# Two fused models on one core: the token lengths applied later, five short stages of the first model made one, readout joined to projection, one modulation moved beside the combination of expert rows

### Which function is being tuned?

```python
def delta_inputs(qkv, ba, conv_w, a_log, dt_bias):
    qkv = silu(depthwise_conv_seq(qkv, conv_w))
    q = l2norm(qkv[..., :DN_QK].reshape(bsz, n, DN_HEADS, DN_DK)) * (DN_DK ** -0.5)
    k = l2norm(qkv[..., DN_QK:2 * DN_QK].reshape(bsz, n, DN_HEADS, DN_DK))
    v = ...
    beta = sigmoid(ba[:, :, :, 0])
    g = -exp(a_log) * softplus(ba[:, :, :, 1] + dt_bias)
    return q, k, v, beta, g

def gated_head_norm(o, z, norm_g):
    on = o * rsqrt(mean(o * o, axis=-1) + EPS) * norm_g
    return on * silu(z)

x = x + gt1 * (heads_x @ w_out[l])
x = x + gt2 * moe_ffn(...)                       # a sum of six weighted expert rows a token, and the shared one
x = rmsnorm(x, g_final)
mod_x, mod_c = silu(c) @ mod_w[0] + mod_b[0], silu(c_ctx) @ mod_w[0] + mod_b[0]   # second model, 1024 -> 3072
h_x = rmsnorm_2(x, norm_g[0]) * (1.0 + sc_x) + sh_x
```

### What was edited?

`qk_norm`, `turn_back` and `delta_gates` become one phase, `between`. Queries and keys stay unscaled; the reciprocal lengths are a 128x48 tile with tokens on the partitions (48 matmuls of one column each) and go into the gates, into the mask step of `delta_blocks` and into the readout. Six of the eight weight blocks, their bias and the store of the gate rows move to `combine`; there the expert rows have two buffers in place of four, and the context is loaded at the end. `delta_readout` becomes the beginning of `output_projection`. Between the lines shown, the gate steps on DVE are those of `delta_gates`.

```diff
-        self.ring = buf("mod_ring", [P, RING, KD, WCH])
+        self.ring = buf("mod_ring", [P, min(RING, self.N), KD, WCH]) if ring is None else ring
...
+def between(K, I, vecs, C, Ktok, Vtok, ba, G):
+    N, W = 2 * H1, NT * H1
...
+        sources = [C[:, H1 + n, :] for n in range(2 * H1)]
+        into = [Ktok[:, h, :, :] for h in range(H1)] + [Vtok[:, h, :, :] for h in range(H1)]
...
             for n, src in enumerate(sources):
...
+                for lo, hi, bank, turned, out in ((0, 4, 0, S["turned_a"], S["out_a"]), (4, NT, 1, S["turned_b"], S["out_b"])):
                     if n >= 2:
                         pe.wait_ge(out, n - 1)
                     for j in range(lo, hi):
...
+                        tr = pe.transpose(K.bank[2 * (n % 2) + bank][:, (j - lo) * P:(j - lo + 1) * P],
                                           src[:, j * P:(j + 1) * P], K.ident)
                     tr.then_inc(turned, 1)
+            for f in range(N):
+                pe.wait_ge(S["sq_done"], f + 1)
+                for j in range(NT):
+                    mm = pe.matmul(NORM_BANK[:, f * NT + j:f * NT + j + 1], sq[:, f, j * P:(j + 1) * P], K.ones[:, 0:1],
+                                   start=True, stop=True)
+            mm.then_inc(S["sum_done"], 1)
+            pe.wait_ge(S["d_step"], 6)
+            for d in range(2):
+                gd = g[:, d, :, :].rearrange("p j h -> p (j h)")
+                pe.matmul(GATE_BANK[:, d * W:(d + 1) * W], K.inc[d], gd, start=True, stop=True)
+                mm = pe.matmul(GATE_BANK[:, (2 + d) * W:(3 + d) * W], K.ones, gd, start=True, stop=True)
+            mm.then_inc(S["sums"], 1)
+            M.part(pe, 0)
+            M.part(pe, 1)
+            M.sum(pe, 0)
+            M.sum(pe, 1)
+            pe.wait_ge(S["sel_set"], 1)
+            pe.wait_ge(S["m_row"], M.N)
+            pe.wait_ge(S["out_a"], N)
+            pe.wait_ge(S["out_b"], N)
+            for h in range(2):
+                pe.matmul(K.bank[h][:, :], sel[:, 0, :], M.row[0:2, h * 512:(h + 1) * 512], start=True, stop=True)\
+                    .then_inc(S["wide_mm"], 1)
         @block.scalar
         def _(act):
...
+            def square(f):
+                if f >= 1:
+                    act.wait_ge(S["sq_done"], f)
+                act.activation(sq[:, f, :], C[:, f, :], ACT.Square).then_inc(S["sq_done"], 1)
+            def turned(n):
                 act.wait_ge(S["turned_a"], n + 1)
...
+                act.activation(into[n][:, 0:4, :], K.bank[2 * (n % 2)][:, :].rearrange("p (j n) -> p j n", n=P),
                                ACT.Copy).then_inc(S["out_a"], 1)
+            for f in range(N):
+                square(f)
+                turned(f)
+            act.wait_ge(S["par_in"], 32)
+            step(act.activation(ea[:, :, :], par[:, 0, :, :], ACT.Exp))
+            act.wait_ge(S["d_step"], 2)
+            step(act.activation(r[:, :, :, :], a[:, :, :, :], ACT.Abs))
+            step(act.activation(r[:, :, :, :], r[:, :, :, :], ACT.Exp, scale=-1.0))
+            step(act.activation(t[:, :, :, :], r[:, :, :, :], ACT.Ln, bias=K.one[:, :]))
+            step(act.activation(r[:, :, :, :], t[:, :, :, :], ACT.Copy))
+            act.wait_ge(S["sum_done"], 1)
+            act.activation(ln[:, :, :], NORM_BANK[:, 0:N * NT].rearrange("p (f j) -> p f j", j=NT), ACT.Sqrt,
+                           bias=K.eps[:, :]).then_inc(S["len_done"], 1)
+            act.wait_ge(S["d_step"], 9)
+            step(act.activation(G["egc"][:, :, :, :], G["cumg"][:, :, :, :], ACT.Exp))
+            step(act.activation(G["egl"][:, :, :, :], gl[:, :, :, :], ACT.Exp))
+            act.wait_ge(S["d_step"], 10)
+            step(act.activation(G["ekd"][:, :, :, :], t[:, :, :, :], ACT.Exp))
+            for d in range(2):
+                step(act.activation(G["beta"][:, d, :, :], ba[:, :, d * 8:d * 8 + 4], ACT.Sigmoid))
+            M.evac(act, 0)
+            M.evac(act, 1)
+            M.to_row(act, 0)
+            M.to_row(act, 1)
+            for h in range(2):
+                act.wait_ge(S["wide_mm"], h + 1)
+                act.activation(K.gate[:, 1, h * 512:(h + 1) * 512], K.bank[h][:, :], ACT.Copy).then_inc(S["wide_out"], 1)
         @block.vector
         def _(dve):
...
+            turned(0)
+            turned(1)
...
+            for n in range(2, N):
+                turned(n)
...
+            dve.wait_ge(S["len_done"], 1)
+            dve.reciprocal(nk[:, :, :], ln[:, :, :]).then_inc(S["inv_done"], 1)
+            dve.wait_ge(S["inv_done"], 1)
+            dve.tensor_copy(G["nk"][:, :, :], by_tile(H1)).then_inc(S["scaled"], 1)
+            dve.tensor_scalar(G["nq"][:, :, :], by_tile(0), DK ** -0.5, None, ALU.mult).then_inc(S["scaled"], 1)
+            dve.wait_ge(S["a_step"], 10)
+            dve.tensor_tensor(G["bn"][:, :, :, :], G["beta"][:, :, :, :], both, ALU.mult).then_inc(S["scaled"], 1)
+            dve.tensor_tensor(G["ekd"][:, :, :, :], G["ekd"][:, :, :, :], both, ALU.mult).then_inc(S["scaled"], 1)
+            dve.wait_ge(S["scaled"], 4)
+            dve.tensor_tensor(G["egc"][:, :, :, :], G["egc"][:, :, :, :], G["bn"][:, :, :, :], ALU.mult).then_inc(S["scaled"], 1)
+            dve.wait_ge(S["scaled"], 5)
...
-                pool.tensor_tensor(Db[:, d], K.ident4, wide("beta", d, j), ALU.mult).then_inc(S["diag"], 1)
+                pool.tensor_tensor(Db[:, d], K.ident4, wide("bn", d, j), ALU.mult).then_inc(S["diag"], 1)
...
-                    pool.tensor_tensor(G["egc"][:, :, :, :], G["egc"][:, :, :, :], G["beta"][:, :, :, :], ALU.mult)\
-                        .then_inc(S["scaled"], 1)
...
-                    dve.tensor_tensor(Em[:, d], Em[:, d], K.incl4[d], ALU.mult).then_inc(S["em_in"], 1)
+                    for h in range(H1):
+                        ins = dve.scalar_tensor_tensor(out=Em[:, d, h, :], in0=Em[:, d, h, :], scalar=G["nk"][:, j, h:h + 1],
+                                                       in1=K.incl4[d][:, h, :], op0=ALU.mult, op1=ALU.mult)
+                    ins.then_inc(S["em_in"], 1)
...
+def output_projection(K, srcT, w, gates, tiles, first_col, delta=None):
...
+        if delta:
+            O, nq, free = delta
+            sq = free[:, :, :, :].rearrange("p h j n -> p (h j n)")[:, 0:JX * H1 * DK].rearrange("p (j n) -> p j n", j=JX)
+            st = c.enter_context(sbuf(nc, "dr_stats", [P, 3, JX * H1], F32))
+            flat = lambda t: t[:, JC:NT, :].rearrange("p j h -> p (j h)")
+            @block.scalar
+            def _(act):
+                act.activation(sq[:, :, :], O[:, :, :], ACT.Square).then_inc(S["sq_done"], 1)
+                act.wait_ge(S["v_step"], 3)
+                act.activation(st[:, 1, :], st[:, 0, :], ACT.Sqrt, bias=K.eps[:, :], scale=1.0 / DK).then_inc(S["rms_done"], 1)
         @block.tensor
         def _(pe):
+            if delta:
+                pe.wait_ge(S["v_step"], 6)
+                for h in range(H1):
+                    for j in range(JX):
+                        tr = pe.transpose(K.bank[4 + h][:, j * P:(j + 1) * P], O[:, j, h * DK:(h + 1) * DK], K.ident)
+                    tr.then_inc(S["turned"], 1)
+                pe.wait_ge(S["head_out"], H1)
             for u, (n, j) in enumerate(units):
                 pe.wait_ge(w_in[n], 16)
...
         @block.vector
         def _(dve):
+            if delta:
+                step = Chain(dve, S["v_step"])
+                heads = lambda t: t[:, :, :].rearrange("p j (h n) -> p (j h) n", n=DK)
+                dve.wait_ge(S["sq_done"], 1)
+                step(dve.tensor_reduce(st[:, 0, :], heads(sq), AX.X, ALU.add))
+                for _ in range(2):
+                    step(dve.tensor_tensor(st[:, 0, :], st[:, 0, :], flat(nq), ALU.mult))
+                dve.wait_ge(S["rms_done"], 1)
+                step(dve.reciprocal(st[:, 2, :], st[:, 1, :]))
+                step(dve.tensor_tensor(st[:, 2, :], st[:, 2, :], flat(nq), ALU.mult))
+                step(dve.tensor_tensor(heads(O), heads(O), st[:, 2, :].unsqueeze(2).broadcast_to([P, JX * H1, DK]), ALU.mult))
+                g = K.colA[:, WHERE_A["dn_norm_g"]:WHERE_A["dn_norm_g"] + 1]
+                for h in range(H1):
+                    dve.wait_ge(S["turned"], h + 1)
+                    dve.scalar_tensor_tensor(out=srcT[:, h, :], in0=K.bank[4 + h][:, :], scalar=g, in1=srcT[:, h, :],
+                                             op0=ALU.mult, op1=ALU.mult).then_inc(S["head_out"], 1)
             for u, (n, j) in enumerate(units):
...
+def combine(K, I, acc, ys, w_of, spare, mods, gate_rows):
+        vec, silu = buf("mod_vec", [P, 4, KD]), buf("mod_silu", [P, KD, 64])
+        rows = spare[:, 0:2 * TOP_K * D].rearrange("p (s k n) -> p s k n", s=2, k=TOP_K)
+        ring = spare[:, 2 * TOP_K * D:2 * TOP_K * D + RING * KD * WCH].rearrange("p (r k n) -> p r k n", r=RING, k=KD)
+        M = Stream(K, S, buf, [(silu, I["mod_w_2"][0], I["mod_b_2"][0], n) for n in range(6)], (4, 5), ring)
+        rows_in = (S["in0"], S["in1"])
```

(174 more changed lines are left out.)

85 lines of the change are left out of this document (7 added, 78 removed).

### What did one profiled run look like?

How to read it: one execution, slowest core, us unless ns; L and a number is a source line. 1 busy time by engine, 2 the same in 40 slices (tenths; PEclk the granted TensorE clock), 3 DMA queues, 4 the chain that set the end, 5 groups by cost and what they waited for, 6 DMA issues and landing times. The chain is left out here.

```text
span 3194.7 us, 48818 instructions
## 1 busy us (share of the span) xinstructions
PE 2564.8 (80%) x19483; PEld 1492.1 (47%) x19483; DVE 1431.8 (45%) x2790; ACT 705.3 (22%) x1324; POOL 498.9 (16%) x462
## 2 busy tenths in 40 slices
PE   5998872877859999995189999778888496989987
PEld 2553241873524444442045565367777143545543
DVE  1551658442511111112688787845554562034442
ACT  2110331011101111110225431112222112134430
POOL 0000123310121111110000000021111220024540
PEclk8999886888779999998599999989999797989998
DMA  5211620010559999995326545244432822011002
GB/s 193 86 54 56 242 74 18 19 35 27 173 210 377 392 423 408 400 389 235 97 84 162 155 136 183 78 109 110 116 103 73 332 106 88 5 34 22 12 4 82
DMA packets 328982, 471.36 MB, mean 148 GB/s; under 512 B 151503, under 2 KB 225155, under 8 KB 304053
## 3 DMA queue, kind: packets, MB, share of 16 engines
q1 hardware_dynamic: 297317, 367.51, 33.6%
q10 hardware_dynamic: 17568, 75.51, 5.9%
q0 software_dynamic: 13872, 25.21, 2.1%
HBM read 413.68 MB, written 76.60 MB: 153 GB/s over the span
## 5 line engine op out<-in xcount | busy, mean ns | idle before, releaser
L1857 PE MATMUL psum<-ex_w,hT 128*64 128x512 f32 (+1 forms) x1104 | 328.7, 615 | 26.1 <-DMA ex_w<-in_exp_w_up 24.4
L1857 PEld LDWEIGHTS psum<-ex_w,hT 128*64 128x64 f32 (+1 forms) x1104 | 125.0, 158 | 224.0 <-issue 221.7
L3760 POOL TENSOR_SCALAR at_p<-at_p,at_stats 128x768 f32<-128x768 f32 x64 | 140.3, 2203 | 270.1 <-DVE at_stats L3778 270.1
L537 PE MATMUL psum<-hT,weights 128*128 128x512 f32 x384 | 166.8, 592 | 0.0
L1873 PE MATMUL psum<-ex_w,slot_act_t 128*64 128x512 f32 (+1 forms) x552 | 163.4, 597 | 1.4 <-DVE slot_act_t L2093 1.4
L2093 DVE COPY slot_act_t<-psum 128x256 f32<-128x256 f32 x45 | 19.1, 425 | 324.0 <-PE psum L1865 324.0
L482 PE MATMUL psum<-const,norm_xn 128*128 128x128 f32 x176 | 31.3, 342 | 123.8 <-DVE norm_xn L457 123.8
L1842 POOL DMA_INDIRECT scratch_ys<-slot_out,slot_row x45 | 45.6, 1014 | 463.6 <-issue 399.1
L2971 PE MATMUL psum<-rs_r_ident,rs_b 64*32 64x96 f32 x1536 | 89.4, 259 | 32.6 <-DVE rs_k_ident L3107 20.2
L537 PEld LDWEIGHTS psum<-hT,weights 128*128 128x128 f32 x384 | 73.0, 190 | 86.7 <-issue 86.1
L235 PE MATMUL psum<-mod_ring,mod_silu 128*64 128x512 f32 x288 | 76.8, 682 | 39.9 <-DMA mod_ring<-in_w_mod 38.3
(11 more groups left out here) (537 smaller groups left out, 5215.5 us busy)
## 6 DMA issues: line engine op xcount, KB each, us to landing
ex_w<-in_exp_w_gate SPq DMA_DIRECT2D x64, 1024.0 KB
ex_w<-in_exp_w_up SPq DMA_DIRECT2D x64, 1024.0 KB
ex_w<-in_exp_w_down ACTq DMA_DIRECT2D x60, 1024.0 KB, 9.7
mod_ring<-in_w_mod SPq DMA_DIRECT2D x12, 2048.0 KB, 13.7
scratch_features<-tokens SPq DMA_DIRECT2D x96, 256.0 KB, 3.9
weights<-in_w_in SPq DMA_DIRECT2D x6, 2048.0 KB, 8.1
mod_ring<-in_mod_w SPq DMA_DIRECT2D x6, 2048.0 KB, 10.0
ex_w<-scratch_ys SPq DMA_DIRECT2D x8, 1536.0 KB, 17.3
```

The costliest lines, as they stand in the source:

```text
L537: mm = pe.matmul(K.bank[2 * (f % 4)][:, :], K.wring[:, n % RING, k, m * P:(m + 1) * P], K.hT[:, k, TC:TT], start=(k == 0), stop=(k == KD - 1))
L1857: mm = pe.matmul(bank[at:at + n, :], XT[:, k, at:at + n], W[:, 0:2, k * DE:(k + 1) * DE], start=(k == 0), stop=(k == KD - 1))
L3760: pool.tensor_scalar(Pm[:, q % 2, u, :], Pm[:, q % 2, u, :], st[:, 3, u:u + 1], None, ALU.mult)\
```

### How long did it take before?

| | |
|---|---|
| time, median of 3 runs | 3198.46 us (3194.67 to 3201.48) |
| the profiled execution: its own time, its span | 3196.45 us, 3194.7 us |
| `qk_norm` begins | 366.09 us |
| transposes of `turn_back`, PE | 435.57 us, 7.95 us for 48 |
| ACT, evictions of `turn_back` | 0.60 us each |
| `gate_par` issued, used | 444.78 us, 447.77 us |
| `delta_blocks` begins | 459.11 us |
| L1077 of `delta_blocks`, 12 passes of 128x512 on DVE | 2.40, 2.13, 2.23, 1.49, 1.47, 1.47 us for each pair, 11.19 us in all |
| L1072 of `delta_blocks`, 8 instructions of 128x128 on DVE | 2.15 us |
| `delta_readout`, first instruction | 698.03 us (ACT, 1.91 us) |
| `delta_readout`, last one | 706.43 us, 3.31 us for 4 (DVE) |
| 2 MB modulation blocks in the phase ahead of `qk_norm`: their first matmuls, each after a wait for the DMA | 325.79, 331.21, 336.63 us |
| matmuls of one such block, PE | 3.65 us |
| `combine`, last instruction on DVE | 1546.54 us, 1.23 us |
| `final_norm`, first instruction | 1549.35 us |
| second model's `norm_turn`, first instruction | 1567.62 us |
| DMA traffic from 366 to 435 us, from 1484.7 to 1546 us | 244 GB/s, 206 GB/s |

### What happened to the run time?

Change in run time: -0.43%.

The changed kernel takes 3186.12 us (median of 5 runs, 3177.99 to 3191.77), the kernel before 3198.46 us: 12.3 us less. The ratio is 0.9957 with a 95% interval of 0.9943 to 0.9972, so 9 to 18 us were gained where 36 had been forecast. The profiled execution has a span of 3185.8 us, 8.9 us under the one of before.

What follows compares the result with a forecast made beforehand. The prediction took the kernel as phases running one behind another, so their lengths add: 49 - 3 + 10 - 20 = 36 us less, giving 3162.5 us, range 3148 to 3178.

Steps and rivals of the forecast that it cites:

- the mask step of the blocks: In `delta_blocks`: eight 128x128 instructions a tile at 2.15 us a tile, 12.9 us for 11.2, some hidden waiting: 3 us more.
- The first stage: From first square to the blocks: VectorE's eight lengths drop out, 93 us become 44, so 49 us less.
- The projection: Its weights load under the readout, so its matmuls begin near 711 us instead of near 721: 10 us less.
- The combination: In `combine`: rows, weights and context share the queues for 68 us, then 9 us of tail: 26 us more.
- The third tile of rows: In `combine`: the third and fourth tile stand behind weight blocks but end before the last block's tail; no added time.
- The strongest way to a slower kernel: In `combine`: rows and weights move at only 244 GB/s, growth 65 us instead of 26, about 3208 us; slower given 0.03.

### Why was the prediction wrong?

The kernel gained 12.3 us where 36 were forecast, and its 3186.1 us lie outside the range of 3148 to 3178 us. The direction held. The main cause of the missing gain is that the mask step of the blocks, once cut into short VectorE instructions, lost about 12 us to GpSimd's work beside it, which the forecast had put at nothing. By the lengths of the changed phases the gain was 17.2 us, 18.8 short of the forecast; the blocks are 11.9 of these, and without them the time would lie inside the range.

**The step that failed: the mask step of the blocks, "3 us more".** Each 128x512 product with the mask became four 128x128 ones with a key length as scalar. They were sized by another group of eight short instructions, 2.15 us a tile, 12.9 us in all. For the instructions alone that was right: with GpSimd idle eight of them take 2.18 us. But the group they were sized by reads PSUM, while these read two SBUF operands, and GpSimd builds the next tile's diagonals and the queries beside them. They took 3.0 to 5.1 us a tile in the five tiles with GpSimd at work from the start and 2.18 us in the last, 25.1 us in all where the long products had taken 10.9, and `delta_blocks` grew by 14.9 us instead of 3. With GpSimd held back until the mask step is done, and no other edit, the same instructions took 14.9 us, the phase 108.7 us in place of 122.1, and the kernel 3167.8 us, 0.9904 of before where the change as made gave 0.9957. That is the main cause of the missing gain, and it is shown. It could have been seen in the trace of before: there the long products with the mask took 1.47 to 1.49 us a pair in the last three tiles and 2.13 to 2.40 in the first three, of which the forecast said only that some was hidden waiting.

The Trainium skill, SBUF — State Buffer, section "Who interferes with whom", says that a VectorE instruction with two SBUF inputs contends with a GpSimd instruction that reads SBUF, and that the order of issue decides which of the two blocks. On the first the traces agree: VectorE's short product is 341 ns in the median and up to 1418 ns, GpSimd's diagonal is 1.04 us and 2.22 us beside the strict product, and VectorE's instructions that read PSUM keep 342 and 677 ns throughout. On the second they settle nothing: in the changed kernel GpSimd and a short product started within 0.01 us of each other and VectorE waited, while with GpSimd held back its diagonal started 0.04 us ahead of the strict product and GpSimd waited.

What of the 14.9 us is which: the mask step +14.2, the strict product -4.3 (GpSimd's work had moved away from it into the mask step), waits for TensorE's row sums +6.1, the start of the phase -1.0. The 14.2 are themselves two things. By an estimate from undisturbed tiles, six times 2.18 us for eight short instructions and six times 1.27 us for two long ones, the short ones are 5.5 us longer by themselves; the other 8.7 us are more time lost to GpSimd, 12.0 in place of 3.3. With the strict product's 4.3 us given back, the loss to GpSimd grew by 4.4 us net against the kernel before. The waits for TensorE go with the granted clock: TensorE sat idle for 3.1 to 5.5 us between its bursts where it had been 2.1 to 3.3, and had a mean clock of 0.65 in the phase where it had been 0.69. That the longer mask step lowered the clock was not tested by itself; with GpSimd held back the mean was 0.67, the idle stretches 2.2 to 3.9 us, and the waits 5.1 us in place of 8.1.

**The first stage.** The forecast gave the one stage that replaces lengths, turning back and gates 44 us, for squares and evictions (12), thin matmuls (11), gates (9) and two weight blocks (12). It took 47.95. The long reciprocals went, as forecast, but two sizes were off against each other: squares and evictions held the path for 8.7 us and not 12, and the 48 thin matmuls took 18.8 us and not 11. The forecast's 11 us are 0.23 us a call; in the trace a call with 128x128 weights has two records of a weight load and two of a pass, 0.39 us together, at a granted clock of 0.55. The tail from the end of the thin matmuls to the blocks took 20.4 us, near the 21 forecast for gates and blocks of weights together.

**The projection.** The forecast was 10 us less, as its weights would load under the readout; it took 10.8 less. The load had stood alone on the path, and now lies under the readout. The close number is in part luck. The forecast had the first product begin near 721 us in the kernel before, where the trace has 718.41, and what the load's wait gave back is 7.9 us. The other 2.7 us came from the first products, which took 7.2 us at a granted clock of 1.00 where they had taken 9.9 at 0.72, and of that the forecast had no word.

**The combination.** The forecast was 26 us more, with the six weight blocks, the expert rows and the context behind one another in the DMA; it took 29.6 more. The transfers took 66.6 us at 394 GB/s, against 68 forecast, with the DMA engines full. Ahead of them stand 1.7 us of small vector loads, and behind them came a tail of 14.1 us, not 9, in which small matmuls for the columns (3.7 us) stand ahead of the last sum and the store. The third tile of rows did come late, by 10 us, and cost nothing, as forecast. The move of the six weight blocks made alone in the kernel before slowed it by 14.6 us (ratio 1.0044, 1.0027 to 1.0060): the combination grew from 52.9 to 81.0 us, and the stage of lengths lost 10.5.

**The strongest way to a slower kernel** supposed 244 GB/s for rows and weights together, which would have made the combination 65 us longer. It did not happen. That figure was the mean of a stage in whose last 9 us almost nothing moved (1 GB/s), and no limit of the DMA: from 374 to 393 us in it the same queue moved 387 GB/s.

**What the forecast left out:** 8.3 us in code that did not change, 5.1 of it in the second model's scan, which lay between 418 and 427 us in six traces of the same code. This is scatter as far as these traces tell, and the gain of 12.3 us by the medians lies between the 8.9 of the two profiled executions and the 17.2 of the changed phases.

### What carries over to other kernels?

Cutting one long VectorE instruction into short ones is not priced by their time alone (here 2.18 us for eight, right when nothing runs beside them): look at what GpSimd does beside them and whether both read SBUF, and if so let GpSimd wait until the short ones are through, where it has slack. In this kernel that one wait was worth 13.4 us of the phase. A transfer moved beside another phase is free only while that phase is not bound by the DMA after the move; add the bytes of both at the measured rate first (26 MB at 394 GB/s, 66.6 us, in a phase of 53). Before a matmul's time is taken from a row, see how many records one call leaves; here 48 calls left 96.

### What did the runs show of the hardware?

- Eight VectorE products of 128x128 with a scalar and two SBUF inputs: 2.18 us with GpSimd idle, up to 5.11 us with it busy. Long products are not spared: in the kernel before, one of 128x512 took up to 1.52 us with the mask and 1.76 us with the strict mask, where an undisturbed one takes 0.68. Nor is it always VectorE that waits: a GpSimd instruction beside two long products took 2.22 us in place of 1.04, and one beside the last short products 2.00 in place of 1.26. What decides which side waits is not shown here. The work delayed on GpSimd was off the path.
- TensorE was busy without a gap for 18.8 us with matmuls of one column, and its mean granted clock was 0.55; in the last 15 us of that it was 0.50, the lower of its two levels. In the 8.7 us ahead, with transposes, it had been 0.79, and in the stretch behind, with matmuls of 512 columns, it was 0.75.
